# ScalarE's function tables loaded by hand around the norms of a two-layer attention, convolution and expert kernel, with one Silu moved

**Profiler page.** One profiled execution on the slowest core, in us unless ns is written; L12 is line 12 of the kernel. 1 busy time (PEld: TensorE's weight loads), 2 busy tenths in 40 slices (PEclk: granted clock), 3 DMA queues, 4 the chain that ended last, 5 costly groups with the idle time before them and its releaser, 6 DMA issues.

```text
span 2132.6 us, 30649 instructions
## 1 busy us (share of the span) xinstructions
PE 1852.3 (87%) x9472; PEld 977.7 (46%) x9473; DVE 858.8 (40%) x1527; ACT 461.4 (22%) x823; POOL 373.6 (18%) x563
## 2 busy tenths in 40 slices
PE   6989999885999788888998899776889899978996
PEld 3455555433545444444444443344444445544543
DVE  1545656556312222222115499576222221222216
ACT  4144444211111111110110565220111111110112
POOL 0010000001111111111105288002111111111114
PEclk9999999997999999999999999887999999999997
DMA  9488011357999999999997202256999999999956
GB/s 407 174 350 320 1 40 39 124 190 301 360 421 395 399 403 394 402 406 387 387 369 258 117 1 118 78 226 268 393 406 400 397 391 407 399 400 391 404 182 221
DMA packets 95680, 625.10 MB, mean 293 GB/s; under 512 B 16128, under 2 KB 16256, under 8 KB 57472
## 3 DMA queue, kind: packets, MB, share of 16 engines
q1 hardware_dynamic: 44640, 499.70, 58.3%
q0 software_dynamic: 26112, 79.72, 10.3%
q10 hardware_dynamic: 24864, 44.84, 5.8%
HBM read 563.38 MB, written 76.28 MB: 300 GB/s over the span
## 4 chain that ended last, share of the span: by engine, by line
PE 55%; DMA 26%; DVE 9%; POOL 3%; issue 3%; ACT 3%; SPq 0%; POOLq 0%; ACTq 0%; DVEq 0%
DMA ring<-in 24%; PE PS L1064 9%; PE PS L1058 9%; PE PS L1071 5%; PE PS L1085 4%; PE PS L1096 3%; PE PS L1290 3%; PE PS L1049 3%; PE PS L986 3%; POOL work L613 3%; PE PS L1040 2%; PE PS L949 2%; PE PS L1004 2%; PE PS L1014 2%; PE PS L1237 2%
## 5 line engine op out<-in xcount | busy, mean ns | idle before, releaser
L1064 PE MATMUL PS<-ring,work 128*64 128x256 f32 x3360 | 418.6, 405 | 116.2 <-DMA ring<-in 99.3
L1064 PEld LDWEIGHTS PS<-ring,work 128*64 128x64 f32 x3360 | 259.1, 146 | 251.9 <-DMA ring<-in 104.4
L1461 DVE TENSOR_TENSOR work<-work,PS 64x256 f32<-64x256 f32 x105 | 44.4, 423 | 523.7 <-ACT work L666 522.8
L1071 PE MATMUL PS<-ring,work 128*64 128x512 f32 x840 | 203.3, 605 | 1.0 <-DVE work L1473 1.0
L1058 PE MATMUL PS<-ring,work 128*128 128x512 f32 x400 | 184.2, 615 | 20.6 <-DMA ring<-in 14.7
L533 POOL COPY col_i<-idx 128x1 int32 (+1 forms) x128 | 23.2, 181 | 794.9 <-PE PS L1096 787.5
L1467 DVE COPY work<-PS 128x1024 f32<-128x1024 f32 x128 | 156.7, 1224 | 14.0 <-PE PS L1096 10.0
L539 POOL DMA_INDIRECT work<-h_rows,col_i x128 | 125.0, 977 | 165.4 <-issue 165.4
L666 ACT ACTIVATE work<-PS 64x256 f32<-64x256 f32 x105 | 39.5, 377 | 520.2 <-PE PS L1064 517.9
L1096 PE MATMUL PS<-cst,work 128*128 128x128 f32 x1040 | 142.5, 281 | 10.6 <-DMA work<-h_rows,col_i 10.6
L1096 PEld LDWEIGHTS PS<-cst,work 128*128 128x128 f32 x1040 | 115.0, 142 | 63.7 <-issue 52.8
(11 more groups left out here) (247 smaller groups left out, 2146.3 us busy)
## 6 DMA issues: line engine op xcount, KB each, us to landing
ring<-in SPq DMA_DIRECT2D x156, 2048.0 KB, 17.8
ring<-in SPq DMA_DIRECT2D x132, 1024.0 KB, 18.3
y_rows<-sq POOLq DMA_DIRECT2D x2, 14336.0 KB, 58.0
y_rows<-work ACTq DMA_DIRECT2D x210, 128.0 KB, 9.4
ring<-in SPq DMA_DIRECT2D x3, 4096.0 KB, 15.4
y_rows<-work ACTq DMA_DIRECT2D x46, 256.0 KB, 11.5
ring<-in SPq DMA_DIRECT2D x2, 3072.0 KB, 15.0
work<-in SPq DMA_DIRECT2D x2, 2048.0 KB, 17.5
```

The costliest lines, as they stand in the source:

```text
L1064: last = mm(bank(6)[64 * q:64 * q + 64, 0:F], lhs(c)[:, 0:64], w13(s)[:, q, c, :], start=(c == 0), stop=(c == DC - 1), tile_position=(0, 6 ...
L1071: last = mm(bank(4)[64 * q:64 * q + 64, :], actT[par][:, kk, 0:64], w2(s)[:, kk, q * 512:(q + 1) * 512], start=(kk == 0), stop=(kk == 1), ...
```

**Timings so far.**

- time, median of 3 runs: 2139.64 us (2133.05 to 2141.0)
- profiled execution, its own time (its span; the profile gives no other): 2132.6 us
- TensorE matmul busy: 1852.3 us (87%)
- VectorE busy: 858.8 us (40%)
- ScalarE busy: 461.4 us (22%)
- GpSimd busy: 373.6 us (18%)
- chain that ended last: PE 55%, DMA 26%, DVE 9%, POOL 3%, issue 3%, ACT 3%

**Computes.**

```python
def rmsnorm(x, w):
    x32 = x.astype(jnp.float32)
    y = x32 * lax.rsqrt(jnp.mean(x32 * x32, axis=-1, keepdims=True) + NORM_EPS)
    return (y * w.astype(jnp.float32)).astype(x.dtype)

# conv_module
    a, g = jnp.split(u, 2, axis=-1)
    u = a * jax.nn.sigmoid(g)
    ...
    u = jax.nn.silu(layernorm(u, n_w, n_b))
    return u @ pw2_w + pw2_b

def swiglu(x, w1, w3, w2):
    return (jax.nn.silu(x @ w1) * (x @ w3)) @ w2

# moe_ffn
    scores = jax.nn.sigmoid((xs @ router_w).astype(jnp.float32))

# reference, in each layer i
        mx = jax.nn.silu(c) @ mod_w[i] + mod_b[i]
        hx = modulate(rmsnorm(xs, norm_mix_w[i]), sh1x, sc1x)
    ...
    return rmsnorm(xs, final_norm_w)
```

**Change tried.** Hand-written table loads are put at nine places: Sqrt ahead of the squares of the norms (job J_X excepted, which follows J_CTX), Sigmoid behind the root of the two expert norms, Silu behind the root of the layer norm and behind the rows that the router writes out, Sqrt behind the first Silu of the condition row, Exp ahead of attention and Sigmoid ahead of the convolution's chunks. The second Silu of the condition row leaves the convolution's loop and runs behind the layer norm's root.

```diff
             def norm_sum(j, squared=False, wait=lambda c: None):
                 src, dst, w, sc, sh, fn = JOBS[j]
+                if j != J_X and not squared:
+                    nc.scalar.preload_act_table(ACT.Sqrt)
                 for c in [] if squared else range(DC):
                     wait(c)
                     square(j, c)
@@
             def norm_apply(j):
                 src, dst, w, sc, sh, fn = JOBS[j]
+                if j in (J_FFN0, J_FFN1):
+                    nc.scalar.preload_act_table(ACT.Sigmoid)
+                elif j == J_LN:
+                    nc.scalar.preload_act_table(ACT.Silu)
+                    a.wait_ge(crow_in, 32)
+                    A(cs_row, cs_row, ACT.Silu).then_inc(crow_rdy, 1)
                 for c in range(DC):
                     a.wait_ge(nrm_mul, 8 * j + c + 1)
                     A(dst(c), dst(c), fn, bias=sh(c), scale=sc(c)).then_inc(nrm_out, 1)
@@
                 for t in range(TT):
                     row_out(t)
+                nc.scalar.preload_act_table(ACT.Silu)
@@
             A(cs_row, cs_row, ACT.Silu).then_inc(crow_rdy, 1)
+            nc.scalar.preload_act_table(ACT.Sqrt)
@@
+            nc.scalar.preload_act_table(ACT.Exp)
             q_copy(0, 0)
@@
             a.wait_ge(zero_out, 32)
+            nc.scalar.preload_act_table(ACT.Sqrt)
             for n in range(DC):
                 a.wait_ge(wo_ev, n + 1)
                 square(J_FFN0, n)
@@
             diagonals(DC - 1)
+            nc.scalar.preload_act_table(ACT.Sigmoid)
             for c in range(DC):
@@
                 if c:
                     side_taps(c - 1, SIDE_TAPS[c - 1] // 2, SIDE_TAPS[c - 1])
-                if c == DC // 2:
-                    a.wait_ge(crow_in, 32)
-                    A(cs_row, cs_row, ACT.Silu).then_inc(crow_rdy, 1)
```

**Estimate beforehand.** Two long expert stages wait for weights or matmuls, so loads count only where ScalarE alone stands between stages. 2.8 + 0.6 + 0.6 - 0.6 = 3.4 us of 2139.6; forecast 2136.5 us, between 2129.5 and 2141.5.

**Effect.** About level: a run takes 0.18% more time than it did.

The changed kernel took 2139.68 us, the median of 20 runs (2132.12 to 2144.57), beside 2137.01 us for the kernel before (20 runs, 2131.04 to 2141.0). The ratio is 1.0018, with a 95% interval of 1.0009 to 1.0026: slightly slower, by 2 to 5.5 us, where a time of 2136.5 us, 3.1 us less than the 2139.64 us of the first three runs, had been forecast. The ratio on record is not the quotient of the two medians, which would be 1.0012. The profiled execution of the changed kernel has a span of 2141.0 us.

What follows compares the result with a forecast made beforehand.

Steps and rivals of the forecast that it cites:

- the very start: First norm's squares: the 1.28 us load moves ahead of them and no longer covers the sum, 0.6 us lost.
- strongest way to a slower time: Expert stages' weight stream eats the norms' gain, start loses 0.6 us, hand loads add two 1.28 us waits: 2143 us; slower 0.03.
- Norm ahead of the convolution, and final norm: Load between last square and root leaves the chain; TensorE's sum remains: 1.28 - 0.58 = 0.7 us won in each.
- Expert norm of layer 1: Norm ahead of the second router: load between last square and root leaves the chain, 0.7 us won.
- Expert norm of layer 0: First layer's expert norm: other work decides in the 4.7 us of waiting behind the root, so nothing counted.
- Layer norm: One of the four norms whose load between last square and root was to leave the chain, 0.7 us won.
- Router's Sigmoid: Second layer's router: its Sigmoid load is on the chain once; half of the load counted as won, 0.6 us.
- Convolution: Condition row's Silu and the 1.28 us load behind it leave the loop; GpSimd's adds set the pace, 0.6 us won.
- The moved Silu: Behind the layer norm's root: load and row, 1.28 + 1.06 us, fit before the first product arrives at 1.28 + 2.64 us.

**Why the prediction was wrong.**

It added up 3.4 us of gain and forecast 2136.5 us, which is 3.1 us less than the median of 2139.64 us that it started from (the sum would give 2136.2); the kernel became slower, at a ratio of 1.0018 (1.0009 to 1.0026). The main cause is one of the new loads, the Sqrt load by hand right behind the first Silu of the condition row. It stands on the path from the norm's apply into attention, and costs 4.1 us in the trace (22.21 us became 26.29 us from the start of that apply to ScalarE's copy of the first query block). With this load alone moved back behind the latent copies the changed kernel came to a ratio of 0.9994 (0.9982 to 1.0006), and the stretch to 22.22 us. The measured time lay inside the stated range of 2129.5 to 2141.5 us all the same; that is the width of the range and no merit of the mechanism.

- **The step that failed: this load was put at nothing, without a reason.** The prediction went through the norms, the router, the convolution and the very start, and said that a load counts only where ScalarE alone stands between two stages. It did not apply that rule to the load behind the condition row's first Silu (nor did it name those ahead of the softmax and behind the first router's rows; ScalarE still has idle time soon behind each of them, 1.33 and 35.01 us). There TensorE had ended its first two groups and waited for ScalarE's copy and square of their result: 1.75 us in the kernel before; 5.82 and 3.30 us in two traces of the changed kernel, which differ by how fast TensorE had come to the wait, while the stretch was 26.29 and 26.48 us. ScalarE had the apply, a Silu load (1.28 us) and the Silu (1.06 us) ahead of that copy, and the change put 1.28 us more there. The prediction's strongest way to a slower time had hand-placed loads that add two 1.28 us waits to the chain, 2143 us; that is near to what happened here and in the layer norm, but it named no place.
- **The load cost more than its own time.** Ahead of TensorE's first sum 1.4 us were lost, behind it 2.7 us, because TensorE came out of the wait at 1.2 GHz: granted clock 0.50 for some 4 us, 3.68 us for 32 matmuls that took 1.97 us at 1.00. The Trainium skill, "TensorE: Matmul & The Clock Gate", Part 1, says that the throttled state is the default and that activity releases it; the trace agrees, with 0.50 behind waits of 3.30 to 8.33 us and 1.00 behind waits of 0.75 to 1.75 us in this place.
- **Norm ahead of the convolution, and final norm: 0.7 us each, as forecast.** From the first square to the apply it was 10.82 us and became 10.10 us; in the final norm, from the last square, 6.23 us became 5.49 us. The load left the chain, and TensorE's sum of the last square took its place, as the prediction had it.
- **Expert norm of layer 1: 1.3 us instead of 0.7.** From the last square to the apply 5.83 us became 4.57 us, of which TensorE's spread gave 0.4 us (1.61 to 1.17 us, at a granted clock of 0.67 before and 1.00 after).
- **Expert norm of layer 0: nothing counted, nothing won.** The root came 1.27 us sooner behind the last square, but from that square to the apply it is 7.57 us in both traces, as the prediction expected.
- **Layer norm: the sign was wrong.** The prediction counted 0.7 us won; 0.75 us were lost. From the last subtraction to the root it was 6.76 us and became 7.51 us, since the load was put behind the wait for the input, not ahead of it, and the squares start 1.28 us later. The prediction had seen just this at the very start, where it counted 0.6 us lost and 0.54 us were, and did not see that the layer norm has the same order. With both loads ahead of those waits the two norms took 4.30 us (before 5.05) and 6.22 us.
- **Router's Sigmoid: 0.6 us forecast, nothing won.** From the apply to the Sigmoid it was 7.06 us and became 7.18 us; the Sigmoid now waits 1.43 us for TensorE's logits. The load had reached only 0.5 us beyond TensorE's last logit matmul, and the 32 logit matmuls took 6.18 us instead of 5.63, at a granted clock of 0.50 and then 0.67 (0.50 and then 0.80 before). Taken with the expert norm ahead of it, from the last square to the Sigmoid, 12.89 us became 11.75: 1.1 us won, of 0.7 + 0.6 forecast.
- **Convolution: 0.6 us forecast, nothing won.** From the first apply to the last subtraction it was 155.59 us and became 156.05 us. GpSimd's adds set the pace there, as the prediction said, so the 3.6 us that left ScalarE's loop were worth nothing. The moved Silu is hidden in the layer norm, as forecast: 1.58 us of idle time remain behind it.

The terms as measured are 0.7 + 1.3 + 0.7 us won, 0.75 + 0.5 + 4.1 us lost: 2.7 us lost, and 3.2 us with the small losses at the router and in the convolution. The medians differ by 2.7 us (2139.68 - 2137.01) and the interval of the ratio stands for 2 to 5.5 us. So the sum has the right size, but that it meets the difference of the medians is in part luck: the two traced executions differ by 8.4 us in all (2132.6 and 2141.0).

What stays open: with this one load added to the kernel before and nothing else, the trace lost 4.2 us in the stretch, but the time stood at a ratio of 1.0000 (0.9991 to 1.0009), where 1.002 would follow. Five loads in that place gave 1.0033 (1.0019 to 1.0048), so the place does reach the end. In the traces the loss is not given back: from the root of the second norm (latent tokens), ahead of the place, to that of the first expert norm the kernel before took 445.1 us, 450.4 with the one load and 454.4 with five; the changed kernel took 448.1 and 449.2 us in its two traces and 444.0 with the load moved back. From that root to the start of the last norm's apply the kernel before took 1652.6 us, 1657.9 with the one load and 1652.9 with five, so nothing comes back there either. The runs of one kernel spread by some 10 us, the trace of the kernel with the one load is of the slowest of its twelve runs, and no cause for its unchanged time was found. That the low clock follows every such wait is shown by four traces with a load there and four without, not for each timed run.

**What to carry to other kernels.**

A table load by hand must go ahead of a wait that ScalarE has anyway, not behind the semaphore that ends it and not between two pieces of work for which another engine waits; price every load of the change by who waits next behind it. Where TensorE is the one that waits, add to the wait what its matmuls lose at the lower clock: here 1.28 us of load became 4.1 us. Work that nobody needs soon (the condition row's Silu) is better put behind the next result that TensorE waits for, which won 2.4 us of the stretch in the trace. The changed kernel with the Silu there was faster than the one before (ratio 0.9984, 0.9973 to 0.9995); how much of that the Silu gave is not shown, as the kernel with the load alone moved back stood at 0.9994 (0.9982 to 1.0006), and at the root of the first expert norm the two traces are only 0.3 us apart (443.7 and 444.0 us from the root of the second norm).

**What the runs showed of the hardware.**

Hand loads cost no more than their own record: five in a row started 1.28 to 1.29 us apart (56.55, 57.84, 59.12, 60.41, 61.70 us), and the next copy began at 62.99 us. The Trainium skill, "ScalarE: Activation LUTs", section "What ACT_TABLE_LOAD costs", gives about 1283 ns for the load and 1380 ns for a drain with every switch; the trace agrees with the first, and shows no gap for the second.

The load placed by the compiler ran while TensorE summed the last square, so moving it ahead saved only what that sum did not cover: 0.7 us of 1.28 in two norms (10.82 to 10.10 us and 6.23 to 5.49 us).
